# Keeping the recurrence keys as logarithms, decayed by ScalarE's exponential instead of GpSimd's product

**Profiler page.** The page is one execution under the profiler, slowest core; times in us unless marked ns, Lnnn a source line. Parts: engine busy times, 40 slices in busy tenths (PEclk is TensorE's granted clock), DMA queues, the critical chain, the costliest instruction groups (busy, mean ns, idle before and its releaser), DMA issues.

```text
span 1559.2 us, 15240 instructions
## 1 busy us (share of the span) xinstructions
PE 1366.1 (88%) x4736; PEld 742.6 (48%) x4737; DVE 727.3 (47%) x1610; ACT 483.1 (31%) x1281; POOL 142.0 (9%) x182
## 2 busy tenths in 40 slices
PE   3999999997997929999889999999799895699992
PEld 2544545564544614444345444455565454344441
DVE  2253698976533431111134539889574145111112
ACT  5434623445223210111143345344531322011110
POOL 0100002220000020000020000122100001110002
PEclk9999999997998959999989999999799997799996
DMA  8681310004112154899662130100401303588865
GB/s 304 222 358 54 108 55 1 1 1 162 54 54 108 50 193 185 349 395 354 256 238 85 54 108 3 51 1 1 162 1 66 143 8 112 198 349 339 345 272 188
DMA packets 56823, 233.52 MB, mean 150 GB/s; under 512 B 6192, under 2 KB 9008, under 8 KB 51888
## 3 DMA queue, kind: packets, MB, share of 16 engines
q1 hardware_dynamic: 37056, 160.82, 27.0%
q0 software_dynamic: 18048, 67.12, 11.1%
q10 hardware_dynamic: 1648, 4.71, 0.8%
HBM read 188.59 MB, written 44.04 MB: 149 GB/s over the span
## 4 chain that ended last, share of the span: by engine, by line
PE 60%; issue 29%; DVE 4%; ACT 3%; DMA 2%; POOL 2%; SPq 0%; POOLq 0%; DVEq 0%; ACTq 0%
PE bank L600 41%; PE bank L746 5%; PE bank L765 4%; PE bank L713 3%; PE bank L636 2%; PE bank L957 2%; PE bank L607 1%; PE bank L710 1%; POOL expert_tokens L1396 1%; DVE AR L1694 1%; DMA expert_tokens<-XC,slots 1%; POOL AR L1387 1%; DVE CB L1677 1%; DVE CB L1685 0%; DMA XC<-expert_tokens 0%
## 5 line engine op out<-in xcount | busy, mean ns | idle before, releaser
L600 PE MATMUL bank<-ring,HT 128*128 128x512 f32 (+1 forms) x1184 | 505.6, 581 | 11.2 <-DVE QT L1977 4.0
L600 PEld LDWEIGHTS bank<-ring,HT 128*128 128x128 f32 x1184 | 221.4, 191 | 258.2 <-issue 240.0
L1968 DVE TENSOR_TENSOR QT<-KT,bank 128x256 f32<-128x256 f32 x32 | 13.5, 421 | 235.0 <-ACT KT L1316 235.0
L600 PE MATMUL bank<-ring,XC 128*128 128x512 f32 x256 | 120.0, 609 | 0.9 <-issue 0.9
L600 PE MATMUL bank<-AR,QT 128*128 128x512 f32 x256 | 115.6, 594 | 1.6 <-DVE QT L1977 1.0
L1316 ACT ACTIVATE KT<-bank 128x256 f32<-128x256 f32 x32 | 12.3, 385 | 259.1 <-PE bank L600 259.1
L746 PE MATMUL bank<-HT,ring 128*128 128x512 f32 x192 | 92.6, 605 | 0.0
L957 PE MATMUL bank<-idn,XC 128*128 128x128 f32 x256 | 35.0, 282 | 45.8 <-DMA XC<-expert_tokens 45.8
L1324 ACT ACTIVATE HT<-bank 128x512 f32<-128x512 f32 x64 | 38.2, 597 | 105.6 <-PE bank L600 105.6
L600 PEld LDWEIGHTS bank<-AR,QT 128*128 128x128 f32 x256 | 46.1, 190 | 49.6 <-issue 48.1
L600 PEld LDWEIGHTS bank<-ring,XC 128*128 128x128 f32 x256 | 47.0, 196 | 45.4 <-issue 45.4
(11 more groups left out here) (273 smaller groups left out, 2025.6 us busy)
## 6 DMA issues: line engine op xcount, KB each, us to landing
ring<-in_w_gu SPq DMA_DIRECT2D x32, 2048.0 KB, 9.9
AR<-in_w_dn SPq DMA_DIRECT2D x32, 1024.0 KB, 13.0
ring<-in_w_in SPq DMA_DIRECT2D x12, 2048.0 KB, 8.1
XC<-expert_tokens POOLq DMA_DIRECT2D x32, 512.0 KB, 8.3
expert_outputs<-HT POOLq DMA_DIRECT2D x32, 512.0 KB, 7.2
expert_tokens<-SC POOLq DMA_DIRECT2D x6, 2048.0 KB, 22.7
ring<-in_w_out SPq DMA_DIRECT2D x4, 2048.0 KB, 8.2
ring<-in_x_wk SPq DMA_DIRECT2D x2, 2048.0 KB, 8.7
```

The lines of the kernel that those rows point to most:

```text
L600: last = nc.tensor.matmul(bank, a, b, start=n == 0, stop=n == len(pairs) - 1)
```

**Timings so far.**

- median of 3 runs: 1562.5 us (1560.84 to 1562.64)
- profiled execution: 1560.77 us, span 1559.2 us
- busy over the span: TensorE 1366.1 us (88%), VectorE 727.3, ScalarE 483.1, GpSimd 142.0
- one head of the recurrence, layer 1, 302.05 to 328.62 us: 26.57 us: TensorE busy 24.57, VectorE 23.95, ScalarE 11.71, GpSimd 7.05
- key products on GpSimd (L1381), 56 of them: median 0.74 and 0.727 us; the full-width one (L1387) 1.45 us
- four projection matmuls between two levels (L746), usual length: 1.88 us

**Reference program.**

```python
def hgrn2_mixer(q_raw, f_raw, i_raw, g_raw, lb, gnorm_gain):
    q = jax.nn.silu(q_raw)
    z = f_raw
    log_f = jnp.logaddexp(jnp.log(lb), jnp.log1p(-lb) + jax.nn.log_sigmoid(z))
    k = (1.0 - lb) * jax.nn.sigmoid(-z)
    v = i_raw
    def step(state, inp):                      # one chunk
        qb, kb, vb, lfb = inp
        b = jnp.cumsum(lfb, axis=2)
        o_inter = jnp.einsum('bhtk,bhkv->bhtv', qb * jnp.exp(b), state)
        diff = b[:, :, :, None, :] - b[:, :, None, :, :]
        decay = jnp.exp(jnp.where(causal, diff, -jnp.inf))
        scores = jnp.einsum('bhtk,bhsk,bhtsk->bhts', qb, kb, decay)
        o_intra = jnp.einsum('bhts,bhsv->bhtv', scores, vb)
        b_last = b[:, :, -1:, :]
        new_state = (jnp.exp(b_last[:, :, 0, :])[..., None] * state
                     + jnp.einsum('bhsk,bhsv->bhkv', kb * jnp.exp(b_last - b), vb))
        return new_state, o_inter + o_intra
```

**Modification.** The key is (1-lb)·sigmoid(-z), and its logarithm is log(1-lb) - z - log(1+exp(-z)). The forget bank stays until VectorE has added it to L1, and BK = BB + E1 is a scan sum minus the log of the key (without its constant). Differences of a level's first half are taken from BK instead of BB, and ScalarE's exponential, with log(1-lb) as its bias, writes the decayed key straight into the level's operand. The undecayed keys KK and the end keys XX are made by ScalarE in the same way. S1, the product that made KK on VectorE, and all products of GpSimd except the gates are gone; VectorE has two sums more per head.

```diff
                 act.wait_ge(sem["lb_ready"], 1)
+                own.done(nc.scalar.activation(c_lb, lb, ACT.Ln, bias=1.0, scale=-1.0))
 
                 def forget(h):
                     bank = em.take("f", h)
                     if h:
                         act.wait_ge(sem["b_ready"], h)
-                    em.empty(nc.scalar.activation(E1, bank, ACT.Exp, scale=-1.0), "f", h)
-                    act.wait_ge(sem["act_emptied"], em.count)
+                    own.done(nc.scalar.activation(E1, bank, ACT.Exp, scale=-1.0))
+                    own.need()
                     own.done(nc.scalar.activation(L1, E1, ACT.Ln, bias=1.0))
-                    own.done(nc.scalar.activation(L2, E1, ACT.Ln, bias=1.0, scale=lb[:, h:h + 1]))
-                    own.need()
-                    nc.scalar.activation(S1, L1, ACT.Exp, scale=-1.0).then_inc(sem["forget"], 1)
+                    nc.scalar.activation(L2, E1, ACT.Ln, bias=1.0, scale=lb[:, h:h + 1]).then_inc(sem["forget"], 1)
+
+                def keys(h):
+
+                    act.wait_ge(sem["b_ready"], h + 1)
+                    if h:
+                        act.wait_ge(sem["product"], PRODUCTS.index(("lv", h - 1, LEVELS)) + 1)
+                    nc.scalar.activation(KK, E1, ACT.Exp, scale=-1.0, bias=c_lb[:, h:h + 1]).then_inc(sem["keys"], 1)
...
                         act.wait_ge(sem["diff"], h * (LEVELS + 1) + n + 1)
-                        own.done(nc.scalar.activation(d[:, :, 0, :], d[:, :, 0, :], ACT.Exp, scale=-1.0))
                         nc.scalar.activation(d[:, :, 1, :], d[:, :, 1, :], ACT.Exp).then_inc(sem["decay"], 1)
+                        if n >= 2:
+                            act.wait_ge(sem["product"], PRODUCTS.index(("lv", h, n - 2)) + 1)
+                        elif h:
+                            act.wait_ge(sem["product"], PRODUCTS.index(("kdT", h - 1)) + 1)
+                        if h * LEVELS + n == 0:
+                            act.wait_ge(sem["levels_zero"], 1)
+                        nc.scalar.activation(k[:, :, 0, :], d[:, :, 0, :], ACT.Exp, scale=-1.0,
+                                             bias=c_lb[:, h:h + 1]).then_inc(sem["kL"], 1)
+                        if n == 2:
+                            keys(h)
...
                     act.wait_ge(sem["diff"], (h + 1) * (LEVELS + 1))
+                    act.wait_ge(sem["product"], PRODUCTS.index(("lv", h, LEVELS - 2)) + 1)
+                    nc.scalar.activation(XX, EQ, ACT.Exp, scale=-1.0, bias=c_lb[:, h:h + 1]).then_inc(sem["kd_ready"], 1)
                     act.wait_ge(sem["kL"], (h + 1) * LEVELS)
                     act.wait_ge(sem["qL"], (h + 1) * LEVELS)
                     own.done(nc.scalar.activation(DE, BB, ACT.Exp))
-                    own.done(nc.scalar.activation(e_end, BB.rearrange("p (t i) -> p t i", t=T)[:, :, P - 1], ACT.Exp))
-                    nc.scalar.activation(EQ, EQ, ACT.Exp, scale=-1.0).then_inc(sem["ends"], 1)
+                    nc.scalar.activation(e_end, BB.rearrange("p (t i) -> p t i", t=T)[:, :, P - 1], ACT.Exp)\
+                        .then_inc(sem["ends"], 1)
...
-                        nc.gpsimd.tensor_tensor(v[0], v[1], v[2], ALU.mult).then_inc(sem["kL"], 1)
...
-                    nc.gpsimd.tensor_tensor(XX, KK, EQ, ALU.mult).then_inc(sem["kd_ready"], 1)
...
                 def log_decays(h):
+
                     dve.wait_ge(sem["forget"], h + 1)
-                    return own.done(nc.vector.tensor_tensor(L2, L2, L1, ALU.subtract))
-
-                def sums(subtracted):
-                    own.need(subtracted)
+                    own.done(nc.vector.tensor_tensor(L2, L2, L1, ALU.subtract))
+                    em.empty(nc.vector.tensor_tensor(E1, em.take("f", h), L1, ALU.add), "f", h)
+                    return own.count, em.count
+
+                def sums(made):
+                    own.need(made[0])
                     for t in range(T):
                         s = slice(t * P, (t + 1) * P)
                         own.done(nc.vector.tensor_tensor_scan(BB[:, s], ones, L2[:, s], 0.0, ALU.mult, ALU.add))
+                    own.need()
+                    dve.wait_ge(sem["dve_emptied"], made[1])
+                    nc.vector.tensor_tensor(BK, BB, E1, ALU.add).then_inc(sem["b_ready"], 1)
...
-                        d = (DE, EQ)[n % 2].rearrange("p (b i) -> p b i", i=2 * half)
-                        b = BB.rearrange("p (b i) -> p b i", i=2 * half)
-                        ref = b[:, :, half - 1:half].broadcast_to((P, SEQ // (2 * half), 2 * half))
-                        return nc.vector.tensor_tensor(d, b, ref, ALU.subtract)
+                        d, k, b = (halves(a, half) for a in ((DE, EQ)[n % 2], BK, BB))
+                        (part, blocks, two, last) = k.ap
+                        both = bass.AP(k.tensor, k.offset, [part, blocks, (two[0] + SEQ, 2), last])
+                        ref = b[:, :, 0, half - 1:half].unsqueeze(2).broadcast_to((P, SEQ // (2 * half), 2, half))
+                        return nc.vector.tensor_tensor(d, both, ref, ALU.subtract)
...
-                    own.need()
+                    dve.wait_ge(sem["b_ready"], h + 1)
                     diff(0).then_inc(sem["diff"], 1)
                     if h:
                         dve.wait_ge(sem["product"], PRODUCTS.index(("lv", h - 1, LEVELS)) + 1)
-                        dve.wait_ge(sem["kd_ready"], h)
-                    nc.vector.scalar_tensor_tensor(KK, E1, one_lb[:, h:h + 1], S1, ALU.mult, ALU.mult)\
-                        .then_inc(sem["b_ready"], 1)
```

More of the change, by code:

```diff
@@ L194 @@
 PRODUCTS = products()
-ON_VECTOR = ("hT", "hxT", "hfT", "q", "lv", "dS", "lg", "pv", "xa", "xo", "pxT", "xx", "rt", "rank")
+ON_VECTOR = ("hT", "hxT", "hfT", "f", "q", "lv", "dS", "lg", "pv", "xa", "xo", "pxT", "xx", "rt", "rank")
 def emptied_by(name):
@@ L208 @@
     EMPTIED["dve"].insert(EMPTIED["dve"].index(("dS", h - 1)) + 1, ("q", h))
+    EMPTIED["dve"].remove(("f", h))
+    EMPTIED["dve"].insert(EMPTIED["dve"].index(("lv", h - 1, LEVELS - 2)) + 1, ("f", h))
 PER_TILE = 6
@@ L232 @@
     "sigma_g", "g_ready",
-    "forget", "queries",
+    "forget", "queries", "keys",
     "b_ready",
@@ L379, in hybrid_block @@
         lb = sb("lb", [HEADS])
-        one_lb = sb("one_lb", [HEADS])
         small = sb("small", [256])
@@ L391, in hybrid_block @@
         OAB = XC.rearrange("p (k t) -> p k t", k=2 * HEADS)
-        E1, L1, L2, S1 = (XC[:, 512 * n:512 * n + 512] for n in range(4))
+        E1, L1, L2, KK = (XC[:, 512 * n:512 * n + 512] for n in range(4))
         G = XC[:, 2048:4096].rearrange("p (t n) -> p t n", t=T)
@@ L402, in hybrid_block @@
         SC_ODD = AB[:, N_RELU * SEQ:(N_RELU + 1) * SEQ]
-        BB, KK, QQ, SCT, KDT, XX = (AB[:, 512 * n:512 * n + 512] for n in range(6))
+        BK, BB, QQ, SCT, KDT, XX = (AB[:, 512 * n:512 * n + 512] for n in range(6))
         SIGMA = TOK[:, 0, :]
@@ L435, in hybrid_block @@
         rn_h = take_small(2 * HEADS).rearrange("p (t n) -> p t n", t=2)
+        c_lb = take_small(HEADS)
         widx = take_small(T * IDX_HEADS).rearrange("p (t n) -> p t n", t=T)
@@ L759, in _ @@
                         if n == LEVELS:
+                            pe.wait_ge(sem["keys"], h + 1)
                             pe.wait_ge(sem["kd_ready"], h + 1)
@@ L1212, in _ @@
                         d = (DE, EQ)[n % 2].rearrange("p (b two i) -> p b two i", two=2, i=half)
+                        k = KLS[n % 2].rearrange("p (b two i) -> p b two i", two=2, i=half)
                         act.wait_ge(sem["diff"], h * (LEVELS + 1) + n + 1)
-                        own.done(nc.scalar.activation(d[:, :, 0, :], d[:, :, 0, :], ACT.Exp, scale=-1.0))
                         nc.scalar.activation(d[:, :, 1, :], d[:, :, 1, :], ACT.Exp).then_inc(sem["decay"], 1)
+                        if n >= 2:
[8 more added lines that the diff above has]
+                            keys(h)
                         if n == K // 2 + 1:
@@ L1367, in _ @@
                 gate(1)
[L1368 to L1380, removed]
-                        nc.gpsimd.tensor_tensor(v[0], v[1], v[2], ALU.mult).then_inc(sem["kL"], 1)
[L1382 to L1386, removed]
-                    nc.gpsimd.tensor_tensor(XX, KK, EQ, ALU.mult).then_inc(sem["kd_ready"], 1)
-                    if h + 1 == HEADS:
-                        gate(T - 1)
-                    pool.wait_ge(sem["kd_ready"], h + 1)
+                gate(T - 2)
+                gate(T - 1)
                 pool.wait_ge(sem["slots_ready"], 1)
@@ L1517, in _ @@
                 em = Emptier(dve, "dve", sem, banks)
-                own.done(nc.vector.tensor_copy(lb, lb_all.rearrange("p l h -> p (l h)")[:, bass.ds(L * HEADS, HEADS)]))
-                own.need()
-                nc.vector.tensor_scalar(one_lb, lb, -1.0, 1.0, ALU.mult, ALU.add).then_inc(sem["lb_ready"], 1)
+                nc.vector.tensor_copy(lb, lb_all.rearrange("p l h -> p (l h)")[:, bass.ds(L * HEADS, HEADS)])\
```

(5 more changed lines are left out.)

**Effect.** Faster: a run takes 0.68% less time than it did.

The changed kernel took 1548.99 us (median of 10 runs, 1543.74 to 1553.77), the kernel before 1560.22 us (10 runs, 1556.37 to 1562.64). The ratio is 0.9932, interval 0.9914 to 0.9951: 11.2 us faster, where 2.2 were forecast (1560.3 against the 1562.5 us known then).

A forecast was written before the change was run, and what follows sets the result against it. TensorE was taken to set the pace, busy 24.57 of 26.57 us per head. Earlier layer starts gave -1.8 us and six head boundaries 0, to about 1560.5 us; predicted 1560.3 us, range 1556.5 to 1564.0.

The forecast's parts named there:

- The six ends of heads come to 0, between -0.3 and +0.7 us each: Boundaries between heads: TensorE's saved 0.47 us wait, the later score copy and the dropped product's 0.7 us net to 0.
- The dropped key product gives 0.7 back before the first level, and the projections fill it: Before the next head's first level: VectorE regains 0.7 us from the dropped key product; projections fill it.
- Inside the levels the products of GpSimd are not waited for: Recurrence levels: TensorE streams and the levels follow; removing 56 GpSimd products pays only where TensorE really waits.
- TensorE starts 0.9 us earlier in each layer: Start of each layer's recurrence: query product runs earlier, TensorE starts about 0.9 us sooner, 1.8 us over two layers.
- The transposes' wait of 0.47 us goes, but output products that start 0.7 us later eat it: Each head's end: TensorE's 0.47 us wait for GpSimd's scaled keys goes; the later score copy delays output products 0.7 us.
- The addition: Sum of the terms for the whole kernel: -1.8 us, to about 1560.5 us.
- The rival of 1565 us: Ends of heads: VectorE's longer end not given back, 0.7 us six times, less 1.8 us; slower had chance 0.16.
- The clock: Projections behind the recurrence-start wait: 3.15 us against 1.88; clock may add to the gain, but counted as nothing.

**Why the prediction was wrong.**

The prediction was 1560.3 us, range 1556.5 to 1564.0. The measured median is 1548.99 us.

**The main cause.** A recurrence head took 26.56 us before and takes 25.12 after. The six boundaries between one head and the next, which I had put at 0, gave about 8.5 us together: 9.8 us that the changed chains explain, less 1.3 at the two starts. The gain has two places.

- At the next head's first level VectorE's chain is 1.0 us shorter. It has one product less: with one idle VectorE product put in its place a head took 25.60 us, 0.48 more, and the kernel 1552.34 us. And the first query product takes 0.43 us where it took 0.95 beside GpSimd. That this makes up the rest of the 1.0 us is read from the timelines; no run shows it by itself.
- At the end of a head TensorE no longer waits 0.47 us for the end keys from GpSimd, and the last score copy starts 0.44 us earlier, although one more sum stands before it. The sum finds room because no GpSimd product runs beside VectorE's scans. With one idle GpSimd product put back there, which nobody waited for, the four scans went from 1.37 to 2.40 us, TensorE's wait for the last score copy from 0.44 to 1.47 us, and a head took 26.14 us: 1.02 of the 1.44 us were lost. The kernel took 1556.08 us.

The 1.02 and the 0.48 us add up to 1.50, near the 1.44, but that proves little. The kernel before has no such sum behind its scans, so its copy came 0.59 us sooner than with the idle product put back, and it had the stretched first query product, which neither run put back. The two differences nearly cancel. In the kernel before itself, keeping the scans and GpSimd's product apart gave only 0.17 us a head (26.39 us).

**"The six ends of heads come to 0, between -0.3 and +0.7 us each": wrong, and this is the failed step.** I let the last score copy slip by 0.7 us, because the new sum would stand behind scans of 2.38 us. I had read that duration as the scans' own. It was the duration beside GpSimd's 1.45 us product, which the change removes; alone they take 1.37 us. The copy came 0.44 us earlier instead, counted from the start of the last decayed level's products. In the run with the idle product back beside the scans it came 0.59 us later than before (323.34 - 317.91 = 5.43 us after those products, against 4.84), near the 0.7 that I had summed: the sum was right for the contention that the change takes away. The profile before had the hint: the scans start at 320.63 us and GpSimd's product at 320.64.

**"The dropped key product gives 0.7 back before the first level, and the projections fill it": right in direction, too small.** From the score copy to the next head's first level it was 5.97 us, and is 5.05, so 0.92 us. The dropped product alone is worth 0.48 us there. The rest fits the first query product, 0.95 us beside GpSimd and 0.43 after, though no run put that back alone. Between the third and fourth head, where no score copy moved (25.93 to 24.93 us), this part shows by itself: 1.00 us. I had set this gain against the slipped copy, and the copy did not slip.

**"Inside the levels the products of GpSimd are not waited for": right.** With 56 idle ones back in the levels, started by the same signals, the heads still took 25.1, 25.1 and 24.9 us and the kernel 1547.2 us. The first level of a head is another matter: with the end keys alone moved to VectorE in the kernel before, TensorE waited 0.84 us there, until just after GpSimd's key product of 1.00 us had ended.

Who is stretched depends on who starts first. With VectorE 0.04 us ahead its product took 0.42 us and GpSimd's 0.97 (0.73 alone); with GpSimd 0.30 us ahead VectorE's took 0.94. The Trainium skill, page "SBUF — State Buffer", section "Who interferes with whom", has it that a VectorE instruction with two SBUF inputs contends with a GpSimd instruction that reads SBUF, and that the order of issue decides which of them blocks. These traces agree.

**"TensorE starts 0.9 us earlier in each layer": too high.** It starts 0.63 us earlier, counted from the clearing of the level tiles (10.71 to 10.08 us), because the first query product takes 1.29 us and not 0.98. It is the same mistake: the 0.98 us were read beside GpSimd's gate product too, which it now overlaps for 1.0 us and not for 0.7.

**"The transposes' wait of 0.47 us goes, but output products that start 0.7 us later eat it": right that it goes, wrong that it is eaten.** With the end keys alone moved to VectorE in the kernel before, and with them the scans freed, the copy started 4.14 us after the last decayed level's products instead of 4.84, and a head took 25.95 us, 0.61 less. The changed kernel keeps 0.44 us of that: its scans start 0.66 us later, because ScalarE has more to do before them, as I had said, and the new sum follows them.

**The addition.** 1562.5 less 1.8 us is 1560.7, not the 1560.5 us that I wrote.

**The rival of 1565 us** needed the longer end of the head to stay. The scans' 1.0 us took it away.

**The clock.** I counted nothing for it. In the profiled pair the changed chains explain 9.8 us. The kernel before has 1.7 us more at the second layer's start: the four projections behind the first level took 3.15 us with a granted clock of 0.67 over 1004.90 to 1010.00 us, and after the change 1.88 us with 1.00 over 997.82 to 1002.00 us. The traces speak for luck and not for the change: the two other kernels that keep this start and its wait (2.90 and 2.89 us), one with the scans held until GpSimd's product was done and one with the end keys on VectorE, took 1.88 us there too. How much of the measured 11.2 us is such luck stays open. For the first of the two the trace shows 0.17 us saved at each of six places, 1.7 us of clock at the second start and 3.1 us between the spans, and yet it took 1556.56 us against 1562.51. Stretches that no edit touches differ by some us between executions: from the cross-attention's first maximum to the ranking of the experts the changed kernel took 73.0 us with a granted clock of 0.87, the one with the idle VectorE product 77.5 us with 0.81. Two windows that lie close to these stretches:

```profile
480.00:552.00 72.00, 59.74 (x285) 41.10 (x284) 37.16 (x85) 16.21 (x52) 0.00 (x0) 0.88 0.17 62
```

```profile
480.00:560.00 80.00, 64.67 (x284) 45.65 (x284) 39.60 (x99) 16.46 (x54) 0.00 (x0) 0.79 0.18 70
```

The columns are the stretch, its length, busy time and count of TensorE, its weight loads, VectorE, ScalarE and GpSimd, then the granted clock, the DMA share and GB/s. TensorE is busy 59.7 us with 285 products in the one and 64.7 us with 284 in the other.

**What to carry to other kernels.**

When a change takes an engine's work away, the durations of the engine beside it are no longer valid: look for each row that overlapped the removed one, and find its length where it runs alone. A wait-free GpSimd instruction is not free if a VectorE instruction on the path runs beside it; putting idle work back shows this in one run. And if VectorE waits anyway at that place, as in the kernel before, the stretched scans cost nothing by themselves (GpSimd's own stretch of 0.19 us cost 0.17 a head), so contention is to be priced on the chain of the new kernel, not of the old.

**What the runs showed that I had not expected.**

- The scans suffer most. Four of them take 1.37 us alone and 2.40 beside one GpSimd product, which itself goes from 1.26 to 1.45 us. That is 1.03 us lost on one engine and 0.19 on the other, nearly the whole product.
- Moving a full-width product from GpSimd to VectorE, the fuller engine, made the kernel before faster (1553.45 against 1562.51 us, of which its trace places 3.9 us in the recurrence), and VectorE's part at the head's end shorter.
- With an idle GpSimd product beside the scans, a wait of 1.46 us in TensorE was followed by a lower clock in one head of three in each layer, and cost 1.69 us more there; in the changed kernel's trace waits of 0.44 us never were. With all idle GpSimd products back, in the levels and beside the scans, it was two heads of three.
- ScalarE's exponential with a bias per partition took 0.51 us where the one without took 0.42 (the level's key and query halves, both 128x256). The Trainium skill, page "ScalarE: Activation LUTs", section "What ACT_TABLE_LOAD costs", gives about 93 ns for each such operand, and the trace agrees with 0.09 us. At the first level shown above it is off TensorE's path: the key half ends at 325.14 us, the query product at 325.21:

```profile
L1224 ACT ACTIVATE CB<-CB 128x256 f32<-128x256 f32 x28 | 11.7, 418 | 11.3 <-DVE CB L1683 11.3
L1231 ACT ACTIVATE CB<-CB,small 128x256 f32<-128x256 f32 x16 | 8.1, 508 | 3.3 <-PE bank L768 3.3
```
